# A two-layer hybrid block: expert rows gathered in split halves, and the small work of the layer's head in a new order

### What does this kernel compute?

```python
for l in range(2):
    mod = silu(c) @ ada_w[l] + ada_b[l]            # 1024 -> 6 x 1024: sh1, sc1, g1, sh2, sc2, g2
    h = rmsnorm(x, norm1_g) * (1 + sc1) + sh1
    p = h @ w_in[l]                                # 2328 columns: xl, gl | q, kc, vc, ks, vs, kw, vw, gates | cv
    y_lru = rglru(xl, gl, ...)                     # 4-tap conv, two gates, a scan over the tokens, times gelu(gl)
    y_att = nsa(q, kc, vc, ks, vs, kw, vw, ...)    # compressed, selected and windowed attention, rope on q and k
    y_cnv = conformer_conv(cv, ...)                # GLU, 31-tap depthwise conv, layernorm, silu
    x = x + g1 * (concat(rms(y_lru), rms(y_att), rms(y_cnv)) @ w_out[l])
    h2 = rmsnorm(x, norm2_g) * (1 + sc2) + sh2
    # 4 groups x 4 experts; a token takes the 2 best experts of its best group
    x = x + g2 * sum_e comb[:, e] * ((silu(h2 @ w_gate[e]) * (h2 @ w_up[e])) @ w_down[e])   # hidden 512
return rmsnorm(x, final_norm_g)
```

### What does the change do?

- `gather` is split in two. `gather_rows` multiplies `sel` (now of type f32r) by the rows held as two f32r parts, `xnh` (a rounded copy) and `xnl` (the rest), into two banks that ScalarE and VectorE copy to `xgt`; `gather_columns` then turns `xgt` by eight transposes. The parts are made once a layer: two copies on ScalarE, two subtractions on VectorE.
- `down` goes through the two halves of its output columns one after the other and signals each.
- The read of the flag and the branch around `dense_pass` stand ahead of the last pass.
- `row_roots` squares half rows, each after its own half of `x` is written.
- In the head the lru columns are projected last (and loaded after `win`), the rope and the duplication of keys stand between the other projections, and the small work on ScalarE follows the new order. VectorE's order was conv taps, lru conv, conv mean, lru gates and scan, rope, conv layernorm, lru norm, key blocks; it is conv taps, rope, conv mean, lru conv, key blocks, conv layernorm, lru gates and scan, lru norm. The last step of the conv branch runs inside the attention of the first token tile. `route`, `crs2` and `hidp` lie in other buffers.

```diff
@@ -173,7 +173,7 @@
...
         "out_ready", "stored", "pool_steps")
-OWN = ("conv", "ada4", "lru", "ada5", "q", "kv", "win", "ada6", "ada7", "cmpk", "cmpv", "ada8", "ada9", "ada10",
+OWN = ("conv", "ada4", "q", "ada5", "kv", "win", "lru", "cmpk", "cmpv", "ada6", "ada7", "ada8", "ada9", "ada10",
        "ada11")
@@ -251,7 +253,8 @@
...
-        sel = sb("sel", [P, TT, P])
+        sel = sb("sel", [P, TT, P], f32r)
+        sel32 = sel[:, :, :].bitcast(f32)
@@ -521,26 +525,36 @@
...
-            def gather(l, i, half):
-                if half == 0:
-                    pe.wait_ge(q["sel_ready"], n("sel_ready"))
-                b = (act_job if half else dve_job)("gather", l, i, half)
...
+            def gather_rows(l, i):
+                pe.wait_ge(q["sel_ready"], n("sel_ready"))
+                for h in range(2):
+                    b = (dve_job if h else act_job)("rows", l, i, h)
+                    for part in (xnh, xnl):
+                        for t in range(TT):
+                            last = mm(b[:, :], sel[:, t, :], part[:, t, h * CH:(h + 1) * CH],
+                                      start=(part is xnh and t == 0), stop=(part is xnl and t == TT - 1))
+                    last.then_inc(q["dve_full" if h else "act_full"], 1)
+            def gather_columns(l, i):
+                for h in range(2):
+                    wait_drained("rows", l, i, h)
+                for half in range(2):
+                    b = (act_job if half else dve_job)("gather", l, i, half)
+                    for k in range(4):
+                        last = nc.tensor.transpose(b[:, k * P:(k + 1) * P], xgt[:, 4 * half + k:D:KD], ident)
+                    last.then_inc(q["act_full" if half else "dve_full"], 1)
@@ -577,15 +591,15 @@
...
                 w = weights(l, i, "d")
                 wait_drained("hidT", l, i)
-                for j in range(FH // P):
-                    for h in range(2):
+                for h in range(2):
+                    for j in range(FH // P):
                         for c in range(4):
                             o = c * QUAD
                             last = mm(opsum[h][o:o + QUAD, :], hidT[i % 2][:, j * P + o:j * P + o + QUAD],
                                       w[c][:, j * D + h * CH:j * D + (h + 1) * CH],
                                       start=(j == 0), stop=(j == FH // P - 1))
-                last.then_inc(q["down_done"], 1)
-                n("down_done")
+                    last.then_inc(q["down_done"], 1)
+                    n("down_done")
@@ -644,26 +658,57 @@
...
                 rows_to_hT(l, 0)
+                def rope(lo, hi):
+                    wait_drained(*{0: ("q", l, 0), 2: ("q", l, 1), 4: ("kcks", l), 6: ("kw", l)}[lo])
+                    b = dve_job("rope", l, lo)
+                    mm(b[:, 0:(hi - lo) * S], C("rot"), raw[:, lo:hi, :], start=True, stop=True)\
...
-                for h in range(2):
-                    last = proj_ch(act_job("lru", l, h), l, "lru", h * D_LRU, 2).then_inc(q["act_full"], 1)
-                used["head", l, "lru"] = written["lru", l, 1]
-                modulation(l, 2, 1, l, "ada5")
                 arrived(l, "q")
                 for h in range(2):
                     last = proj_ch(act_job("q", l, h), l, "q", h * 2 * P, 2).then_inc(q["act_full"], 1)
                 used["head", l, "q"] = written["q", l, 1]
+                modulation(l, 2, 1, l, "ada5")
                 arrived(l, "kv")
                 b = act_job("kcks", l)
                 proj_ch(b, l, "kv", 0, 1)
                 proj_ch(b, l, "kv", 2 * P, 1, at=S).then_inc(q["act_full"], 1)
                 proj_ch(act_job("vc", l), l, "kv", P, 1).then_inc(q["act_full"], 1)
+                rope(0, 2)
+                rope(2, 4)
+                arrived(l, "win")
+                proj_ch(act_job("kw", l), l, "win", 0, 1).then_inc(q["act_full"], 1)
+                rope(4, 6)
+                proj_tok(act_job("vs", l), l, "kv", 3 * P, P).then_inc(q["act_full"], 1)
+                used["head", l, "kv"] = written["vs", l]
+                rope(6, 7)
+                proj_tok(act_job("vwin", l), l, "win", P, P + 3 * NH).then_inc(q["act_full"], 1)
+                used["head", l, "win"] = written["vwin", l]
+                b = dve_job("conv_mean", l)
+                pe.wait_ge(q["conv_sum"], n("conv_sum"))
+                sum_rows(b, cacc, "dve_full")
+                arrived(l, "lru")
+                proj_ch(act_job("lru", l, 0), l, "lru", 0, 2).then_inc(q["act_full"], 1)
+                dup = C("dup").rearrange("p (a b) -> p a b", a=2)
+                pe.wait_ge(q["rope_ready"], n("rope_ready"))
+                for h in range(NKV):
+                    b = dve_job("blk", l, h)
+                    mm(b[:, 0:S], dup[:, h, :], raw[:, 4, :], start=True, stop=True)
+                    mm(b[:, S:2 * S], dup[:, h, :], vcT, start=True, stop=True).then_inc(q["dve_full"], 1)
+                for h in range(NKV):
+                    b = act_job("kcat", l, h)
+                    mm(b[:, :], dup[:, h, :], raw[:, 5:7, :], start=True, stop=True).then_inc(q["act_full"], 1)
+                proj_ch(act_job("lru", l, 1), l, "lru", D_LRU, 2).then_inc(q["act_full"], 1)
+                used["head", l, "lru"] = written["lru", l, 1]
+                b = act_job("conv_sd", l)
@@ -671,45 +716,7 @@
...
-                b = dve_job("conv_mean", l)
-                pe.wait_ge(q["conv_sum"], n("conv_sum"))
-                sum_rows(b, cacc, "dve_full")
-                proj_tok(act_job("vs", l), l, "kv", 3 * P, P).then_inc(q["act_full"], 1)
-                used["head", l, "kv"] = written["vs", l]
...
-                used["head", l, "win"] = written["vwin", l]
                 modulation(l, 3, 0, l, "ada6")
-                modulation(l, 3, 1, l, "ada7")
@@ -722,6 +729,7 @@
...
                     used["head", l, name] = written["cmp", l]
+                modulation(l, 3, 1, l, "ada7")
@@ -743,12 +752,19 @@
...
                 last.then_inc(q["dve_full"], 1)
+                mod_cols(l, 3)
+                b = act_job("lru_rms", l)
+                pe.wait_ge(q["lru_sq"], n("lru_sq"))
+                sum_rows(b, thr, "act_full")
@@ -818,27 +834,29 @@
...
-                for half in range(2):
-                    gather(l, 0, half)
+                pe.wait_ge(q["xl_ready"], TT * (l + 1))
+                gather_rows(l, 0)
                 if l < L - 1:
                     mod_cols(l + 1, 1)
+                gather_columns(l, 0)
                 for i in range(NPAIR):
+                    if i == NPAIR - 1:
+                        pe.wait_ge(q["routed"], l + 1)
+                        full = pe.value_load(flag[0:1, 0:1], min_val=0, max_val=1)
+                        with pe.If(full > 0):
+                            dense_pass(l)
                     up(l, i, "g")
                     if i:
                         scatter(l, i - 1)
                     selection(l, i)
                     up(l, i, "u")
                     if i < NPAIR - 1:
-                        gather(l, i + 1, 0)
+                        gather_rows(l, i + 1)
                     transpose(l, i)
                     if i < NPAIR - 1:
-                        gather(l, i + 1, 1)
+                        gather_columns(l, i + 1)
                     down(l, i)
                 scatter(l, NPAIR - 1)
-                pe.wait_ge(q["routed"], l + 1)
-                full = pe.value_load(flag[0:1, 0:1], min_val=0, max_val=1)
-                with pe.If(full > 0):
-                    dense_pass(l)
@@ -876,17 +894,29 @@
...
-            def row_roots(tiles_apart=False):
-                if tiles_apart:
-                    A(stat[:, 6:7], C("eps"), ACT.Sqrt)
-                for t in range(TT):
-                    if tiles_apart:
-                        act.wait_ge(q["x_done"], n("x_done"))
-                    step(A(arena[:, t * D:(t + 1) * D], x[:, t, :], ACT.Square, accum_out=stat[:, t:t + 1]))
+            def row_roots(marks):
+                A(stat[:, 10:11], C("eps"), ACT.Sqrt)
+                for h, t in marks:
+                    if marks[h, t]:
+                        act.wait_ge(*sem_at(q, marks[h, t]))
+                    at = D + t * D + h * CH
+                    step(A(arena[:, at:at + CH], x[:, t, h * CH:(h + 1) * CH], ACT.Square,
+                           accum_out=stat[:, 2 * h + t:2 * h + t + 1]))
                     own()
-                    A(stat[:, 2 + t:3 + t], stat[:, t:t + 1], ACT.Sqrt, bias=C("eps"), scale=1.0 / D)\
-                        .then_inc(q["norm_root"], 1)
+                    if h == 0:
+                        A(stat[:, 4 + t:5 + t], stat[:, t:t + 1], ACT.Identity, bias=C("eps"), scale=1.0 / D)
+                    else:
+                        A(stat[:, 6 + t:7 + t], stat[:, 2 + t:3 + t], ACT.Sqrt, bias=stat[:, 4 + t:5 + t], scale=1.0 / D)\
+                            .then_inc(q["norm_root"], 1)
@@ -1460,28 +1480,54 @@
...
```

(138 more changed lines are left out.)

176 lines of the change are left out of this document (54 added, 122 removed).

### What did one profiled run look like?

One profiled execution on the slowest core, in us unless ns is written; L12 is line 12 of the kernel. 1 busy time (PEld: TensorE's weight loads), 2 busy tenths in 40 slices (PEclk: granted clock), 3 DMA queues, 4 the chain that ended last, 5 costly groups with the idle time before them and its releaser, 6 DMA issues.

```text
span 1007.7 us, 14254 instructions
## 1 busy us (share of the span) xinstructions
PE 902.2 (90%) x5936; PEld 517.9 (51%) x5936; DVE 375.9 (37%) x985; ACT 213.2 (21%) x468; POOL 0.5 (0%) x5
## 2 busy tenths in 40 slices
PE   2599868997999999999959995889889999999994
PEld 0388634554555544555327883445455553555531
DVE  0376283634422232222233818364351232212323
ACT  1331325413111101111031133342221101111012
POOL 0000000000000000000000000000000000000000
PEclk9899978999999999999969998799979999999998
DMA  9998538934299999999993656660419999999971
GB/s 337 390 369 254 188 147 303 386 147 167 112 375 386 428 388 385 384 392 423 367 369 105 200 180 231 227 275 0 167 41 375 419 396 385 384 388 427 385 307 64
DMA packets 63102, 293.54 MB, mean 291 GB/s; under 512 B 2484, under 2 KB 12852, under 8 KB 50744
## 3 DMA queue, kind: packets, MB, share of 16 engines
q1 hardware_dynamic: 62880, 292.01, 73.4%
q10 hardware_dynamic: 152, 0.54, 0.2%
HBM read 291.49 MB, written 1.05 MB: 290 GB/s over the span
## 4 chain that ended last, share of the span: by engine, by line
PE 83%; DVE 8%; ACT 3%; DMA 2%; issue 2%; SPq 1%; DVEq 0%; ACTq 0%
PE bank L562 22%; PE bank L531 12%; PE bank L371 11%; PE bank L584 11%; PE bank L775 6%; PE bank L417 4%; PE bank L599 3%; DMA ring<-ada_w_in 2%; PE bank L518 2%; PE bank L381 2%; PE bank L492 1%; PE bank L720 1%; PE bank L507 1%; PE bank L446 1%; PE bank L573 1%
## 5 line engine op out<-in xcount | busy, mean ns | idle before, releaser
L562 PE MATMUL bank<-ring,arena 128*32 128x512 f32 x2048 | 226.0, 593 | 0.0
L562 PEld LDWEIGHTS bank<-ring,arena 128*32 128x32 f32 x2048 | 64.6, 110 | 143.0 <-issue 142.5
L531 PEld LDWEIGHTS bank<-sel,xn 128*128 128x128 f32 x512 | 124.2, 334 | 12.0 <-issue 11.7
L531 PE MATMUL bank<-sel,xn 128*128 128x128 f32 x512 | 128.3, 407 | 0.1
L371 PE MATMUL bank<-hT,ring 128*128 128x256 f32 x512 | 114.3, 385 | 2.7 <-ACT hT L897 2.7
L584 PE MATMUL bank<-ring,hidT 128*32 128x512 f32 x1024 | 113.2, 594 | 1.6 <-ACT hidT L925 1.6
L371 PEld LDWEIGHTS bank<-hT,ring 128*128 128x128 f32 x512 | 98.0, 193 | 20.0 <-issue 3.4
L1259 DVE SCALAR_TENSOR_TENSOR raw<-bank,wslot,grow 128x512 f32<-128x512 f32 x32 | 22.6, 748 | 156.6 <-PE bank L584 156.6
L417 PE MATMUL bank<-ring,scz 128*32 128x512 f32 x384 | 53.5, 685 | 22.6 <-DMA ring<-ada_w_in 22.6
L584 PEld LDWEIGHTS bank<-ring,hidT 128*32 128x32 f32 x1024 | 32.5, 110 | 69.8 <-issue 68.1
L1275 DVE TENSOR_TENSOR x<-bank,x 128x512 f32<-128x512 f32 x64 | 40.1, 684 | 66.6 <-PE bank L599 66.4
(11 more groups left out here) (237 smaller groups left out, 783.5 us busy)
## 6 DMA issues: line engine op xcount, KB each, us to landing
ring<-moe_w_gate_in SPq DMA_DIRECT2D x32, 2048.0 KB, 11.5
ring<-moe_w_up_in SPq DMA_DIRECT2D x32, 2048.0 KB, 11.8
ring<-moe_w_down_in SPq DMA_DIRECT2D x32, 2048.0 KB, 9.4
ring<-ada_w_in SPq DMA_DIRECT2D x24, 2048.0 KB, 14.0
ring<-w_in_in SPq DMA_DIRECT2D x8, 2048.0 KB, 17.9
ring<-w_out_in SPq DMA_DIRECT2D x4, 2048.0 KB, 13.7
ring<-cmp_k_w_in SPq DMA_DIRECT2D x2, 2048.0 KB, 14.5
ring<-cmp_v_w_in SPq DMA_DIRECT2D x2, 2048.0 KB, 8.5
```

Source lines behind the costliest of these rows:

```text
L531: last = mm(b[:, (k % 4) * P:(k % 4 + 1) * P], xn[:, t, k:D:KD], sel[:, t, :], start=(t == 0), stop=(t == TT - 1))
L562: last = mm(b[o:o + QUAD, :], xg[:, k, o:o + QUAD], w[j][:, k * CH:(k + 1) * CH], start=(k == 0), stop=(k == KD - 1))
```

### How fast was the old version?

| | before |
|---|---|
| device time, median of 3 (lowest to highest) | 1009.12 us (1008.03 to 1010.51) |
| the profiled execution: its time, its span | 1009.63 us, 1007.7 us |
| PE (matmul) busy | 902.2 us, 90% |
| DVE busy, ACT busy | 375.9 us, 213.2 us |
| mean granted TensorE clock | 0.944 of full speed |
| moved by DMA | 293.54 MB, mean 291 GB/s |
| first conv projection to first attention scores, layer 0 | 47.13 to 160.98 us |
| start of one expert pass to the next, layer 0 | 301.54 to 333.51 us |
| last product of the last pass to first conv projection of layer 1 | ends 510.03, starts 529.49 us |

### Did it help?

Run time went down by 8.3%.

The changed kernel takes 925.5 us (median of 4 runs, 922.75 to 927.58), against 1008.72 us before (4 runs on the same chip). The ratio is 0.9171 with a 95% interval of 0.9143 to 0.9199. The profiled execution has a span of 925.8 us against 1007.7 us.

What follows compares the result with a forecast made beforehand. TensorE was taken to bound the old expert passes, weight transfers the new ones after the first. Savings of 2 x (24 + 12 + 3 + 4) = 86 us, minus about 3 us for new waits, gave 926 us, within 905 and 950.

Steps and rivals of the forecast that it cites:

- TensorE's work as the limit of the old passes: Expert passes: TensorE alone sets the pace, busy all 32.00 us; the new gather cuts its need to 27.2 us a pass.
- The slower end that the forecast feared: Shared banks' order stalls TensorE in the head, drains cost 3 us or more a pass: 1025 us; chance of slower 0.02.
- The transfers as the new limit: Expert stage: after the first passes, transfers of 12.6 MB weights a pass set the end, at an estimated 29.8 us.
- 24 us less in each expert stage: Each layer's expert stage: 24 us saved, since weight transfers set the end once the ring's one pass of lead is used.
- The 37 us that the forecast named for TensorE's work alone: Each layer's expert stage: the saving TensorE's reduced work alone would give, 37 us, which the forecast did not expect in full.
- The layer's end, 4 us each: End of each layer: 4 us saved without the branch's issue stretches there, with half-row squares and the result a half earlier.
- 12 us a layer in the head: Head of each layer: work stays, TensorE's gaps waiting for VectorE mostly close beside projections, saving 12 us.
- 3 us around the first gather: First gather of each layer: saves 5 us of products, pays about 2 us for drains and making the parts: 3 us.

### Why the prediction came out as it did

The forecast was 926 us and the measured time 925.5 us, but the terms of the sum were not so near: the expert stage was sized too large and the head too small, and the two errors cancel. The main cause of the measured outcome is a pair of nearly equal parts, the head's new order and the gather in split halves. With the new order of the head undone, and nothing else, the kernel took 969.3 us, 43.8 us more; with the float32 gather put back, and nothing else, it took 968.6 us, 43.1 us more (one execution each). Together that is 86.9 us, more than the 83.2 us gained, so by this difference all else in the change adds nothing on balance: what moving the branch saved at the layer's end it cost ahead of the last pass.

- **TensorE's work as the limit of the old passes: right.** The forecast was that TensorE alone sets the old passes (busy 32.00 of 32 us) and that eight f32r products and eight transposes instead of 32 float32 products bring its work to 27.2 us a pass. The early passes take 27.7 us; with the old gather back they take 32 us again. The 0.5 us between are in the main two things: transposes that cost 1.13 us, not 0.9, and the copy of the rows out of their banks ahead of them, counted as nothing, which shows as a gap of 0.36 us. The slower end that the forecast feared, 3 us or more a pass at this place and 1025 us in all (a time for which it gave no sum), did not come.
- **The transfers as the new limit: right as a mechanism.** The forecast was that the weights' transfers set the end of the stage once TensorE needs less time. The DMA share in the passes rose from 0.95 to 1.00 and the rate from 396 to 426 GB/s. A pass of 12.6 MB at 427 GB/s takes 29.5 us, for which the forecast had 29.8. With half the bytes the late passes fell to 27.7 us.
- **24 us less in each expert stage: mis-sized.** It was 15.9 and 14.4 us. The estimate itself, stages of 224 us, comes near to what the kernel without any branch shows (227.5 and 227.0 us, its last down product starting when the last weights land). What it left out is the branch around the dense pass, moved ahead of the last pass and given no price there: that is the step that failed. TensorE stops there for 4.5 us, its next 64 products run at a lower clock (8.77 us instead of 7), and the stages take 232.3 and 233.8 us. The other 3.5 and 3.0 us are the size of the transfers' limit, which the forecast set too low. The 37 us that the forecast named for TensorE's work alone are too many as well: a stage holds seven gathers, 7 x 4.8 = 34 us by its own terms, and with half the bytes to load the stages fell by 27.5 and 27.1 us.
- **The layer's end, 4 us each: mis-sized, and not a gain of its own.** The forecast took the two old stops at the end of layer 0, 1.72 and 3.30 us, for the branch's and counted them as gone. They were the branch's: they go when it goes, and the end of layer 0 fell by 7.6 us, that of layer 1 by 2.9 us. But the cost moved with the branch. With only the branch put back behind the last pass the end grew by 7.9 and 1.5 us, the stages shrank by 6.5 and 6.0 us, and the time stayed (926.95 us). Only leaving the branch out is faster, 919.6 us. The half-row squares and the down product by halves are worth little: with them, but with the branch at its old place, layer 0 ends in 19.8 us where the old kernel took 19.5, and layer 1 in 13.5 where it took 14.9. With the two stops taken off (2.04 + 4.23 us, before 1.72 + 3.30 us), layer 0 comes to 13.5 and 14.5 us, so they save about 1 us a layer.
- **12 us a layer in the head: too small by a third.** It was 17.7 and 19.8 us, and 19.8 and 20.6 us by the run that undid the new order alone. The forecast counted idle time only, and of that it had the right size: TensorE's idle between conv projection and first scores fell from 14.5 to 3.0 us, 11.5 us. What it left out is that the gaps also lowered the granted clock of the work between them, to 0.86 of 2.4 GHz on the mean in a window of 58 us, a mix of its two levels, 1.2 and 2.4 GHz. With the gaps filled the clock is 1.00 in that half, and TensorE's busy time fell by 4.2 us in layer 0. In layer 1 TensorE's busy time in the windows of that stretch was 43.21 + 58.50 = 101.7 us before and 49.17 + 44.82 = 94.0 us after, 7.7 us less. With the new order undone the idle time (14.3 us in layer 0) and the low clock (0.87) came back together. The forecast had this row (0.78 in the last 30 us of it) and gave it no price.
- **3 us around the first gather: about right.** It was 2.1 and 1.2 us, and 0.4 and 1.7 us ahead of it, though both engines make the split parts there.

The cost of the branch is a stop of TensorE's instruction stream. The dense pass it jumps over is long (16 experts, two token tiles). Ahead of the last pass of layer 0, at the same place in the program, the stop was 1.9 us with half the bytes to load, 2.0 us with the old gather and 4.5 us in the changed kernel. In none of the three is it a wait for weights: the gate weights of that pass had landed 11.9, 8.7 and 0.4 us before the product ahead of the stop ended. With the branch behind the last pass there was no stop at this place, and without any branch TensorE stood for 1.8 us until the gate weights landed. In layer 1 of the changed kernel 1.3 of 4.4 us are such a wait, and the chain shows what comes behind it:

```profile
859.33 21.45 DMA ring<-moe_w_gate_in
880.79 3.04 issue
883.83 8.77 PE bank L576 x64
```

The windows of the DMA queues around that place in layer 0 (queue, packets, MB, share of the engines), first of the changed kernel in 14 us, then with half the bytes in 12 us:

```profile
q1 hardware_dynamic: 411, 5.96, 100.4%
q8 instruction: 1, 0.02, 0.5%
q14 instruction: 1, 0.01, 0.1%
```

```profile
q1 hardware_dynamic: 340, 2.52, 54.4%
q8 instruction: 1, 0.02, 0.5%
```

One packet of 16 KB on the instruction queue q8 stands in each window, and its times fit the stop. In the changed kernel it starts 1.7 us after the product ahead of the stop has ended, while the engines are full of weights (DMA share 0.99 in the stop). With half the bytes and with the old gather it starts 0.9 us before that end, for the queue of weights is in a pause there (0.31 and 0.42 in the stop). In all three TensorE goes on 1.7 to 1.8 us after the packet has ended, and in layer 1 after 1.6 to 1.7 us. In the kernel without a branch no such packet starts between 436 and 448 us, the stretch around this place. The Trainium skill, page "Runtime: NRT & Kernel Launch", section "Instruction fetch mechanics", says that a taken branch to a place outside the pages held makes the engine fetch the target page by DMA before it goes on. The traces agree: the stop comes with the branch, goes with it, and ends 1.6 to 1.8 us behind an instruction packet. That this packet queues behind the weights is the reading that fits the three sizes; no run isolates it, and the read of the flag was never moved without the branch. The page "Advanced Engine Details and Errata" of the Trainium skill, section "Control Flow Timing", puts a compare-and-branch at about 108 ns; that may hold for the instruction, but the stop measured here, with the read of the flag, is 1.9 to 4.5 us.

### What carries over to other kernels?

When a stage is bound by one engine and another stands at 0.95, what is taken from the first beyond the second's own time is lost: here 4.3 us a pass were freed on TensorE, and about 2 us a pass came out. Gaps of TensorE can cost more than their length, because the work between them runs at a lower clock: here closing 11.5 us of gaps a head brought 18 to 20. A branch over a long block is not removed by moving it: count its stop at the new place too, and measure both. A place where the engine waits anyway and the DMA queues are not full should be the cheapest, but no run here tried one.

### What was not expected of the hardware?

- The stop at the branch depends on what the DMA engines do at that moment: 1.9 us at a DMA share of 0.31 within the stop, 2.0 us at 0.42, 4.5 us at 0.99. In all of them TensorE goes on 1.6 to 1.8 us after a 16 KB instruction packet has ended.
- After a stop of 4.4 to 4.6 us at the branch, or of 2.7 to 2.8 us for weights, TensorE's next 64 products took 8.77 us instead of 7.00, 1.7 us on top of the stop, and once 9.26 us (7 stops in the kernels with the new gather). Of 19 stops of 1.4 to 2.5 us in the expert passes 17 were followed by 7.1 us, the other two by 7.8 and 8.6 us.
- Loads of 2 MB from memory ran at 425 to 429 GB/s over whole passes in which the transfers had no pause; with a pause in each pass the mean was 395 and 396 GB/s.
- Once the transfers set the pace, a gate or up piece lands 17 us after its issue by the median (before: 11.5 and 11.8 us). That more of them are on the way at once is argued, not shown.
